# Suffix sums from two fp32r parts, in front of the gate product, and a meta product over 128 rows

### What is the reference?

```python
log_a = jax.nn.log_sigmoid((z_g @ w_gla_gate[l]) + b_gla_gate[l]) / GLA_GATE_TAU
...
G = jnp.cumsum(log_a.reshape(B, nc, CHUNK, GLA_HEADS, GLA_DK), axis=2)
G_tot = G[:, :, -1]
k_dec = kc * jnp.exp(G_tot[:, :, None] - G)        # a suffix sum of log_a
dS = jnp.einsum('bnthk,bnthv->nbhkv', k_dec, vc)
...
out = (jnp.einsum('bnkgqs,bnskd->bnqkgd', p[..., :n_win], vw)
       + jnp.einsum('bnkgqm,bmkd->bnqkgd', p[..., n_win:], v_meta))
```

### What does the change do?

The suffix product of the 15 steps becomes two fp32r products, of a high part of the log decays (ScalarE, a copy that rounds) and a low part (VectorE, the difference); GpSimd rounds the matrix of ones, once. The suffix product moves in front of the gate product of the same step. The two parts lie where the window attention's values (`v_0`, `v_m`) lay. The last tile's product runs over 128 rows and no longer 32, with a matrix that is zero below. The two own tiles keep the f32 product. The meta product of the window attention runs over 128 rows and no longer 64, of which the lower 64 are zeroed once.

```diff
@@ sbuf
+    with ExitStack() as early:
+        la_hi = early.enter_context(nc.sbuf_tensor("la_hi", [P, KEYW], F32R))
+        la_lo = early.enter_context(nc.sbuf_tensor("la_lo", [P, KEYW], F32R))
     v_0 = [sbuf1(f"v_0{t}", [P, KV_HEADS * HD]) for t in range(TILES)]
-    v_m = sbuf1("v_m", [4 * META, 4 * HD])
+    v_m = sbuf1("v_m", [P, 4 * HD])
...
+    later_r = sbuf1("later_r", [P, 2 * P], F32R)
@@ GpSimd
-        for pi in range(TILES + 6):
+        for pi in range(TILES + 1):
+            x_roots(pi)
+        pool.wait_ge(cst_in, 16 * CONSTS)
+        pool.tensor_copy(later_r[:, :], later_sums).then_inc(later_ok, 1)
+        for pi in range(TILES + 1, TILES + 6):
             x_roots(pi)
@@ ScalarE
+        def gate_hi(n):
+            act.wait_ge(carry_ok, n - TILES + 1)
+            act.wait_ge(suf_mm, n)
+            if n == TILES:
+                act.wait_ge(pv_mm, 2 * TILES)
+            act.activation(la_hi[:, :], la[n % 2][:, :], ACT.Copy).then_inc(la_hi_ok, 1)
...
             if j < 3:
+                gate_hi(n - 1)
                 prep_tok(j)
             if 1 < j < PRE - 1:
                 prep_squares(n + 2)
+            if j >= 3:
+                gate_hi(n - 1)
             if j > 3:
                 prep_tok(j)
...
         gate(NT - 1)
+        gate_hi(NT - 1)
@@ VectorE
+        def gate_lo(n):
+            dve.wait_ge(la_hi_ok, n - TILES + 1)
+            dve.tensor_tensor(la_lo[:, :], la[n % 2][:, :], la_hi[:, :].bitcast(F32), ALU.subtract).then_inc(la_lo_ok, 1)
...
         for i in range(2):
+            dve.memset(pt[i][4 * META:P, 4, :], 0.0)
+        dve.memset(v_m[4 * META:P, :], 0.0).then_inc(pad_ok, 1)
...
             if j > FILL or j == 0:
                 turned_z(n)
+            if j >= 1:
+                gate_lo(n - 1)
...
         log_gate(NT - 1)
+        gate_lo(NT - 1)
@@ TensorE, attend
-            pe.matmul(ATT[:, c * 4 * HD:(c + 1) * 4 * HD], p[0:4 * META, 4, :], v_m[:, :], start=True, stop=False)
+            pe.matmul(ATT[:, c * 4 * HD:(c + 1) * 4 * HD], p[:, 4, :], v_m[:, :], start=True, stop=False)
@@ TensorE, suffix
             pe.wait_ge(dec_ok, n)
-            pe.wait_ge(la_ok, n + 1)
-            pe.wait_ge(carry_ok, n - TILES + 1)
-            rows, sums = (OLD, later_old) if n == NT - 1 else (slice(0, P), later)
-            pe.matmul(SUF[:, 0:KEYW], sums[rows, :], la[i][rows, :], start=True, stop=True).then_inc(suf_mm, 1)
+            pe.wait_ge(la_lo_ok, n - TILES + 1)
+            if n == TILES:
+                pe.wait_ge(later_ok, 1)
+            sums = later_r[:, P:2 * P] if n == NT - 1 else later_r[:, 0:P]
+            pe.matmul(SUF[:, 0:KEYW], sums, la_hi[:, :], start=True, stop=False)
+            pe.matmul(SUF[:, 0:KEYW], sums, la_lo[:, :], start=False, stop=True).then_inc(suf_mm, 1)
@@ TensorE, loop
             kz(n, n - 1 if j else None)
+            if j >= 2:
+                suffix(n - 2)
             if j >= 1:
                 gate(n - 1)
-            if j >= 2:
-                suffix(n - 2)
```

More of the change, by code:

```diff
@@ L151, in program @@
     ident, snk, prev_mask = cst[:, 0:P], cst[:, P:P + HEADS], cst[:, P + HEADS:HEAD_CST]
-    later_chunk, fold, later, later_old = (cst[:, HEAD_CST + i * P:HEAD_CST + (i + 1) * P] for i in range(4))
+    later_chunk, fold = (cst[:, HEAD_CST + i * P:HEAD_CST + (i + 1) * P] for i in range(2))
+    later_sums = cst[:, HEAD_CST + 2 * P:HEAD_CST + 4 * P]
     in_chunk = cst[:, HEAD_CST + 4 * P:HEAD_CST + 4 * P + 2]
@@ L308, in program @@
     f_in, t_in = [sem(f"f_in{i}") for i in range(FEAT_SLOTS)], [sem(f"t_in{i}") for i in range(3)]
-    init, gate_w_ok = sem("init"), sem("gate_w_ok")
+    init, gate_w_ok, pad_ok, later_ok = sem("init"), sem("gate_w_ok"), sem("pad_ok"), sem("later_ok")
     x_first_ok, f_edge_in, e_hi_ok, e_lo_ok = (sem(n) for n in ("x_first_ok", "f_edge_in", "e_hi_ok", "e_lo_ok"))
@@ L316, in program @@
     gate_mm, abs_ok, exp_ok, ln_ok = sem("gate_mm"), sem("abs_ok"), sem("exp_ok"), sem("ln_ok")
-    la_ok = sem("la_ok")
+    la_ok, la_hi_ok, la_lo_ok = sem("la_ok"), sem("la_hi_ok"), sem("la_lo_ok")
     suf_mm, dec_ok, carry_ok, kd_ok, kd_hi_ok = (
@@ L1166, in vector @@
         for i in range(2):
+            dve.memset(pt[i][4 * META:P, 4, :], 0.0)
+        dve.memset(v_m[4 * META:P, :], 0.0).then_inc(pad_ok, 1)
+        for i in range(2):
             dve.memset(z_s[i][:, RANK:RANK + 1], 1.0)
@@ L1207, in vector @@
                           ALU.mult)
-        dve.tensor_tensor(v_m[:, :].rearrange("p (b g d) -> p b g d", b=2, g=2),
+        dve.tensor_tensor(v_m[0:4 * META, :].rearrange("p (b g d) -> p b g d", b=2, g=2),
                           B[6][0:4 * META, 3 * P:4 * P].rearrange("p (b d) -> p b d", b=2).unsqueeze(2).broadcast_to(
@@ L1593, in attend @@
                 pe.wait_ge(q_t_ok, TILES)
+                pe.wait_ge(pad_ok, 1)
             elif c == 0:
@@ L2045, in layouts @@
                              (after | (t[:, None] == 0)) / TAU,
-                             ((t[:, None] > t[None, :] % OLD_ROWS) | (t[:, None] == 0)) / TAU,
+                             (((t[:, None] > t[None, :] % OLD_ROWS) | (t[:, None] == 0)) & (t[:, None] < OLD_ROWS)) / TAU,
                              (t[:, None] // CHUNK == np.arange(2)[None, :]) / TAU],
```

### Where does the old version spend its time?

The page is one execution under the profiler, slowest core; times in us unless marked ns, Lnnn a source line. Parts: engine busy times, 40 slices in busy tenths (PEclk is TensorE's granted clock), DMA queues, the critical chain, the costliest instruction groups (busy, mean ns, idle before and its releaser), DMA issues.

```text
span 399.8 us, 7150 instructions; the slowest of 8 cores (396.7 to 399.8 us)
## 1 busy us (share of the span) xinstructions
PE 386.4 (97%) x2731; PEld 353.3 (88%) x2731; DVE 276.5 (69%) x503; ACT 255.9 (64%) x487; POOL 19.9 (5%) x43
## 2 busy tenths in 40 slices
PE   4999999999999999999999999999999999999994
PEld 3886887798999999999689999999999998888883
DVE  2647975479888988888776877766767675644335
ACT  4768859798888788576555876647465656443214
POOL 0011000023111111000000000000000000000000
PEclk9999999999999999999999999999999999999998
DMA  7999950078755564115935567664646395966002
GB/s 181 320 290 279 330 188 0 2 259 228 252 182 187 181 209 141 54 50 164 313 109 158 170 215 245 213 211 175 221 139 203 131 299 206 261 211 209 2 2 105
DMA packets 21746, 72.92 MB, mean 182 GB/s; under 512 B 2416, under 2 KB 3408, under 8 KB 21712
## 3 DMA queue, kind: packets, MB, share of 16 engines
q1 hardware_dynamic: 21424, 72.07, 56.3%
q10 hardware_dynamic: 288, 0.39, 0.3%
HBM read 71.40 MB, written 1.05 MB: 181 GB/s over the span
## 4 chain that ended last, share of the span: by engine, by line
PE 83%; DMA 8%; DVE 2%; ACT 2%; SPq 2%; issue 1%; POOL 0%; ACTq 0%; DVEq 0%
PE bank L1890 10%; PE bank L1889 10%; PE bank L1891 10%; PE bank L1937 5%; PE bank L1938 5%; PE bank L1936 5%; PE bank L1466 4%; PE bank L1468 4%; PE bank L1467 4%; DMA raw_t<-own_tok 4%; PE bank L1660 3%; PE bank L1662 3%; PE bank L1661 3%; DMA raw<-w_in 3%; DMA raw<-w_out 2%; PE bank L1517 2%
## 5 line engine op out<-in xcount | busy, mean ns | idle before, releaser
L995 DVE SCALAR_TENSOR_TENSOR wl<-raw,gains,wh 128x512 fp32r<-128x512 f32 (+1 forms) x127 | 91.9, 780 | 17.0 <-ACT wh L605 16.9
L605 ACT ACTIVATE wh<-raw,gains 128x512 fp32r<-128x512 f32 (+1 forms) x127 | 85.2, 739 | 20.6 <-DMA raw<-w_gu 9.9
L1889 PE MATMUL bank<-ht_hi,wh 128*128 128x256 f32 x352 | 97.6, 277 | 0.1
L1890 PE MATMUL bank<-ht_lo,wh 128*128 128x256 f32 x352 | 97.4, 277 | 0.0
L1891 PE MATMUL bank<-ht_hi,wl 128*128 128x256 f32 x352 | 97.4, 277 | 0.0
L1889 PEld LDWEIGHTS bank<-ht_hi,wh 128*128 128x128 f32 x352 | 66.1, 188 | 0.5 <-issue 0.5
L1890 PEld LDWEIGHTS bank<-ht_lo,wh 128*128 128x128 f32 x352 | 66.1, 188 | 0.0
L1891 PEld LDWEIGHTS bank<-ht_hi,wl 128*128 128x128 f32 x352 | 66.1, 188 | 0.0
L993 DVE TENSOR_TENSOR wl<-raw,wh 128x1024 fp32r<-128x1024 f32 x22 | 26.7, 1224 | 20.7 <-ACT wh L603 20.7
L603 ACT ACTIVATE wh<-raw 128x1024 fp32r<-128x1024 f32 x22 | 23.1, 1060 | 26.5 <-PE bank L1938 17.7
L1466 PE MATMUL bank<-kz_hi,p_hi 128*128 128x272 f32 x120 | 36.1, 301 | 0.1
(11 more groups left out here) (244 smaller groups left out, 786.8 us busy)
## 6 DMA issues: line engine op xcount, KB each, us to landing
raw<-w_gu SPq DMA_DIRECT2D x44, 512.0 KB, 4.8
raw<-w_down SPq DMA_DIRECT2D x22, 512.0 KB, 4.7
raw_t<-pre_tok SPq DMA_DIRECT2D x16, 512.0 KB, 4.5
raw_f<-pre_feat SPq DMA_DIRECT2D x15, 512.0 KB, 6.3
raw<-w_in SPq DMA_DIRECT2D x14, 512.0 KB, 9.1
raw<-w_out SPq DMA_DIRECT2D x8, 512.0 KB, 4.9
home<-w_in SPq DMA_DIRECT2D x4, 512.0 KB, 12.2
home<-w_kz SPq DMA_DIRECT2D x4, 272.0 KB, 10.5
```

Source lines behind the costliest of these rows:

```text
L605: e = act.activation(hi[:, o:o + w], src[:, o:o + w], ACT.Copy, scale=g)
L995: e = dve.scalar_tensor_tensor(out=lo[:, c], in0=src[:, c], scalar=g, in1=hi[:, c].bitcast(F32), op0=ALU.mult, op1=ALU.subtract)
L1889: pe.matmul(out, w_hi, hi, start=k == 0 and m % 2 == 0, stop=False)
L1890: pe.matmul(out, w_hi, lo, start=False, stop=False)
```

### How long did it take before?

| | before |
|---|---|
| time, median of 3 runs | 399.75 us (399.62 to 400.73) |
| the profiled execution's own time | 401.74 us |
| its span, slowest core (2) | 399.8 us |
| spans of the 8 cores | 396.7 to 399.8 us |
| granted clock of the 8 cores | 0.995 to 0.998 |
| TensorE busy | 386.4 us, 97% |
| VectorE busy | 276.5 us, 69% |
| ScalarE busy | 255.9 us, 64% |
| GpSimd busy | 19.9 us, 5% |
| TensorE's share of the chain that ended last | 83% |

### What did the forecast say?

The prediction took TensorE to bound the loop and what follows. From 399.75 us it took 2.9 for the suffix products and 0.5 for the meta product, added 0.5 for stalls, and reached 396.9 us, between 395.5 and 399.0.

### Did it help?

Change in run time: +1.3%.

The changed kernel is slower: 404.3 us against 399.7 us, recorded ratio 1.0129 with a 95% interval of 1.0102 to 1.0155. Executions in which the cores of a die show a lower granted clock (0.93 on two cores of the one at 421.37 us) are left out of all comparisons, so the changed kernel's time is the median of 404.04, 404.32 and 406.28 us.

What follows compares the result with a forecast made beforehand.

Steps and rivals of the forecast that it cites:

- TensorE sets the pace: In the loop, TensorE is busy for all 78.30 of 78.3 us, so time taken from it comes off the end.
- The f32 product costs 0.43 us and the two products in its place 0.24, so 0.19 us a step and 2.9 us in all: Suffix product in the loop: two fp32r products replace one f32 product, gaining 2.9 us in 15 steps.
- The meta product gains an estimated 0.5 us: Window attention: 128 rows remove part of the 1.4 us TensorE stood ahead of four weight loads, estimated at 0.5 us.
- The low part is wanted only behind the next tile's 24 products, so most of it fits in: Loop steps: the longer chain through ScalarE and VectorE, about 0.4 us per added operation, mostly fits before TensorE needs it.
- 0.5 us of stalls: Loop steps that also split weights: VectorE lags there, so 0.5 us is taken off the gain.
- VectorE goes to 93% busy in the loop and keeps up: Loop: a 256-column subtraction of about 0.4 us a step raises VectorE from 85% to some 93% busy.
- The suffix product in front has slack for the gate: Loop steps: putting the suffix product before the gate product delays the gate by 0.24 us, which slack absorbs.
- The strongest way to the other side: Loop: added work and hand-overs make TensorE wait some 0.35 us in 15 steps, about 401.6 us; slower had chance 0.07.
- Behind the loop TensorE stays the limit, so the gain reaches the end: After the loop: TensorE still bounds the kernel, so the loop's gain carries through to the end time.

### Why was the prediction wrong?

The prediction was 396.9 us, faster, with a range of 395.5 to 399.0; the kernel took 404.3 us against 399.7 us, 4.6 us slower.

**The main cause: VectorE makes the low part of the log decays too late in two steps.** The new suffix product needs a low part that VectorE makes. In loop steps 1 and 2 the program puts it behind the low part of the next frames (1.21 us), in step 2 also behind the decayed keys. TensorE, which had stood there before for only 0.5 us, in front of the first outer product, now stood 1.14 and 2.55 us. On five of eight cores the granted clock then fell from 1.00 to means of 0.72 to 0.81 over 6 us (it moved between 2.4 and 1.2 GHz), and these cores needed 1.6 us more than the other three. The Trainium skill, "TensorE: Matmul & The Clock Gate", Part 1, says that an idle TensorE is taken back to 1.2 GHz and that activity releases it. The five cores agree with that; on the other three the same waits left the clock at 1.00. With the low part moved ahead of this work in these two steps, and nothing else, the kernel took 400.7 us instead of 404.3, and the clock stayed at 1.00 on all cores.

**The rest of the miss.** 400.7 us is still 3.8 us above the prediction. The stretch with the first three suffix products stayed 0.7 us longer than before, and the 12 intervals behind it gained nothing (76.0 us against 75.6), as VectorE had hardly any time left in the steps in which it also splits weights, and made the low part late once more at the end of the loop.

Step by step:

- *TensorE sets the pace.* Right for ordinary steps: it had been busy for all of 78.30 us, and each new wait lengthened the loop. Wrong for the steps with a weight split, where VectorE, busy for 6.18 to 6.36 of 6.50 us before, took over.
- *The f32 product costs 0.43 us and the two products in its place 0.24, so 0.19 us a step and 2.9 us in all.* Right in kind and nearly in size: the two take 0.24 us, and steps without a wait are 0.19 to 0.29 us shorter. How much of this is the product depends on the order: ahead of the gate product, an ordinary step takes 6.42 us with the f32 product and 6.23 to 6.33 with the two; behind it, 6.52 and 6.21. The Trainium skill, "FP8 and Floating Point Precision", TensorE Precision Notes, says that true FP32 makes four passes through the array; here the f32 product took 0.43 us beside 0.12 for one fp32r product, 3.6 times as much.
- *The meta product gains an estimated 0.5 us.* Right in kind, too small: alone it made the kernel 0.7 us faster by the medians (399.3 us) and 1.1 us by the recorded ratio of 0.9972.
- *"The low part is wanted only behind the next tile's 24 products, so most of it fits in."* This is the step that failed. It compared when the part is wanted with how long the two operations take (0.4 us each), and did not follow VectorE's order, in which other work stood between them.
- *0.5 us of stalls.* They were 5.9 us as recorded, in six of 15 steps. Counted between the starts of products they are longer, since the record of a matmul is longer than its share of the engine: a wait recorded as 0.48 us moved the start of the suffix product from 0.12 to 0.77 us behind the product ahead of it, and its step became 0.6 to 0.8 us longer than its neighbours.
- *VectorE goes to 93% busy in the loop and keeps up.* It was busy for 88% of the same 78.3 us, and on average it kept up: with the added work done on both engines but TensorE not waiting for it, the kernel took 399.9 us and the loop was no longer than before. The average hid the steps with a weight split. The low part adds 0.41 us to the 6.18 to 6.36 us there, and wherever in the order it was made for TensorE to use, these steps took 6.8 to 7.15 us; only the first of them fell to 6.65 us, on some cores, with the low part early in all steps. The fourth small wait, 0.80 us, came from order: VectorE had to wait for gate inputs that TensorE turned only just before it asked for the low part. With the low part ahead of these inputs this interval fell from 5.13 to 4.61 us, and the stretch with the four small waits took 75.3 us on the median core, against 75.9 in the changed kernel and 75.6 before.
- *The suffix product in front has slack for the gate.* It holds up the gate product whenever it waits itself, but that is not the cause: with the gate first again the kernel still took 403.7 us.
- *The strongest way to the other side.* It had the right kind of mechanism, waits on the hand-over from ScalarE to VectorE, in the wrong form: 0.35 us in every step, with no loss of clock. The chance given to the kernel being slower, 0.07, was far too small.
- *Behind the loop TensorE stays the limit, so the gain reaches the end.* Not on every core. In the output projection TensorE waited up to 1.8 us for the states in the changed kernel and at most 0.5 before, and the stretch from the loop to the feed-forward took up to 37.5 us against 36.7. With the parts made but not used it took up to 39.2 us, and the waits for the states, up to 2.3 us, were longest on the cores on which VectorE had waited longest for the high parts of the projection's weights. The metric takes the slowest core, so this counts. Why it grew with the change was not tested and stays open.

### What carries over to other kernels?

When a product is split into parts that two other engines make, walk the program order of the last engine in the chain, in the first and last loop steps too, where the order differs: what stands between input ready and part made is the new wait, however low the busy share is. Look at the busy share of single steps and not only at the mean: 85% on average was 95 to 98% in the steps with a weight split. Price a stall on TensorE with the clock it may lose, not only with its idle time. An f32 product of 64 rows among products of 128 rows became cheaper here when it was padded with zero rows; try it where one stands.

### What was not expected of the hardware?

- The same two waits, 1.14 and 2.55 us within 0.01 us on all eight cores, stood ahead of a fall of the clock on five cores and of none on three (stretch of 26.2 against 24.6 us, in the same execution).
- The unit with an f32 product of 64 rows between products of 128 rows took 2.11 us, and 1.72 us with the same product over 128 rows, though the columns are the same. The Trainium skill, "TensorEngine Tiling (Array Packing)", Key Properties, says that changing the tiling mode drains TensorE. The 0.39 us would be in line with it if the product of 64 rows ran in another mode, which no run here shows.
- With the f32 suffix product ahead of the 96-row gate product an ordinary step was 0.10 us shorter than behind it (6.42 against 6.52). With the two fp32r products that order gave nothing (6.23 to 6.33 ahead of it, 6.21 behind it).
